# Conformer taps in twelve groups instead of three convolutions, and three groups of FFN taps a step on two sets of pads

## The edit

The 31 Conformer taps are cut into groups of 8, 8, 8 and 7, and a group is put behind every second tile of branch 0 (tiles 0, 2, ... 22), so that a block's convolution ends with tile 6, 14 or 22. The FFN has a second set of four pads, in the space of `merged`, used by steps 1, 3, 5 and 7; steps 1 to 8 run all taps of a block in one group, followed by the projections of the same block.

```diff
-CONF_GROUPS = [(0, 9), (9, 9), (18, 9), (27, 4)]
-CONF_AT = (2, 10, 18)
+CONF_GROUPS = [(0, 8), (8, 8), (16, 8), (24, 7)]
...
-        fpad = [amb(67584 + 3408 * i, 1704) for i in range(4)]
+        fpads = [[amb(o + 3408 * i, 1704) for i in range(4)] for o in (67584, 53952)]
...
+        def fset(q):
+
+            return q % 2 if q < 9 else 0
+
+        def pads_free(l, q, b):
+
+            if q < 2:
+                return ("fpadz%d" % q, l)
+            return ("cv_ps", l, q - 2 if q < 9 else q - 1, 0 if b == 0 else 2)
...
-                            if br == 0 and 3 * m + b in CONF_AT:
-                                conf_conv(l, CONF_AT.index(3 * m + b))
+                            if br == 0 and (3 * m + b) % 2 == 0:
+                                conf_taps(l, (3 * m + b) // 8, (3 * m + b) % 8 // 2)
...
+            def conf_taps(l, b, gi):
+
+                if gi == 0:
+                    w.wait_ge(("glu", l, 3, 0 if b == 0 else 2))
+                    for c in range(4):
+                        take_l("uc", l, c, b)
+                bs = [seqs(b, ps[:, bankL("uc", l, c, b), :]) for c in range(4)]
+                k0, n = CONF_GROUPS[gi]
+                w.wait_ge(("conf_dg", l, gi))
+                i = conv(bs, cdg[gi], lambda p, k: window(cpad[p], 15, 15, b, k), range(k0, k0 + n), gi == 0, gi == 3)
+                if gi == 3:
+                    i.then_inc(*M.up("uc_ps", l, b))
...
             def ffn_up_conv(l):
                 for q in range(12):
+                    if 0 < q < 9:
+                        for b in BLOCKS:
+                            ffn_taps(l, q - 1, b, 0, 3 if b == 0 else 9)
+                            up(l, q, b, range(4))
+                            if b == 0 and l == 0:
+                                mod_group(1, q)
+                        continue
...
             def ff_pads(l, q, b, ps_):
-                if q == 0:
-                    w.wait_ge(("fpadz", l))
-                elif b == 0:
-                    w.wait_ge(("cv_ps", l, q - 1, 0))
-                else:
-                    w.wait_ge(("cv_ps", l, q - 1, 2))
+                w.wait_ge(pads_free(l, q, b))
...
             def ffn(l):
                 for q in range(12):
+                    if 0 < q < 9:
+                        for b in BLOCKS:
+                            ff_gelu(l, q - 1, b)
+                            ff_pads(l, q, b, (0, 2))
+                        continue
...
                 load(2)
+                w.wait_ge(("wo_ps", l, 7, 2))
+                for p in range(4):
+                    i = zero(grid_borders(fpads[1][p]))
+                i.then_inc(*M.up("fpadz1", l))
```

More of the change, by code:

```diff
@@ L318, in program @@
         cpad = [amb(61504 + 3264 * i, 1626) for i in range(4)]
-        cdg = [amb(74560 + 2304 * i, 128 * n).rearrange("p (k n) -> p k n", k=n) for i, (_, n) in enumerate(CONF_GROUPS)]
+        cdg = [amb(74560 + 2048 * i, 128 * n).rearrange("p (k n) -> p k n", k=n) for i, (_, n) in enumerate(CONF_GROUPS)]
         tgs = [amf(82560 + 2048 * i, 512) for i in range(3)]
@@ L716, in ffn_taps @@
                 bs = [rows(b, ps[:, bankL("cv", l, q, r, b), :]) for r in range(4)]
-                i = conv(bs, dg[:, o + t0:o + t1, :], lambda p, tap: grid(fpad[p], b, *tap), taps[t0:t1], t0 == 0,
+                i = conv(bs, dg[:, o + t0:o + t1, :], lambda p, tap: grid(fpads[fset(q)][p], b, *tap), taps[t0:t1], t0 == 0,
                          t1 == len(taps))
@@ L1073, in ff_pads @@
             def ff_pads(l, q, b, ps_):
-                if q == 0:
-                    w.wait_ge(("fpadz", l))
-                elif b == 0:
-                    w.wait_ge(("cv_ps", l, q - 1, 0))
-                else:
-                    w.wait_ge(("cv_ps", l, q - 1, 2))
+                w.wait_ge(pads_free(l, q, b))
                 for p in ps_:
                     w.wait_ge(("up_ps", l, q, p, b))
-                    h.activation(out=grid(fpad[p], b, 1, 1), in_=rows(b, ps[:, bankF("up", l, q, p, b), :]),
+                    h.activation(out=grid(fpads[fset(q)][p], b, 1, 1), in_=rows(b, ps[:, bankF("up", l, q, p, b), :]),
                                  func=AF.Copy).then_inc(*M.up("ff_pad0", l, q, p, b))
@@ L1157, in act_program @@
                         gates(l, 0, m, (b,))
-                        if 3 * m + b in CONF_AT:
-                            conf_uc(l, CONF_AT.index(3 * m + b))
-                        if 3 * m + b == CONF_AT[0] + 3:
+                        if (3 * m + b) % 8 == 6:
+                            conf_uc(l, (3 * m + b) // 8)
+                        if 3 * m + b == 9:
                             conf_squares(l, 0)
@@ L1419, in ff_pads @@
             def ff_pads(l, q, b, ps_):
[L1420 to L1425, removed]
+                w.wait_ge(pads_free(l, q, b))
                 for p in ps_:
                     w.wait_ge(("up_ps", l, q, p, b))
-                    h.tensor_copy(out=grid(fpad[p], b, 1, 1), in_=rows(b, ps[:, bankF("up", l, q, p, b), :])
+                    h.tensor_copy(out=grid(fpads[fset(q)][p], b, 1, 1), in_=rows(b, ps[:, bankF("up", l, q, p, b), :])
                                   ).then_inc(*M.up("ff_pad1", l, q, p, b))
@@ L1444, in ffn @@
                 for q in range(12):
+                    if 0 < q < 9:
+                        for b in BLOCKS:
+                            ff_product(l, q - 1, b)
+                            ff_pads(l, q, b, (1, 3))
+                            if b == 0 and l == 0:
+                                mod_add(1, q)
+                        continue
                     if q:
@@ L1733, in pool_program @@
                 for p in range(4):
-                    i = zero(grid_borders(fpad[p]))
-                i.then_inc(*M.up("fpadz", l))
+                    i = zero(grid_borders(fpads[0][p]))
+                i.then_inc(*M.up("fpadz0", l))
                 ff_diag(l, 0)
```

## The computation

```python
za, zb = jnp.split(zc, 2, axis=-1)
uc = dwconv1d(za * jax.nn.sigmoid(zb), p["conf_dw_w"], p["conf_dw_b"], CONF_PAD)   # 31 taps, 512 channels
...
uf = h2 @ p["ffn_up"]                                                              # 5632 channels
uf = dwconv2d(uf.reshape(B, grid_rows, GRID_W, 2 * D_FF), p["ffn_conv_w"], p["ffn_conv_b"])   # 3x3; context: 3 taps
ff_a, ff_v = jnp.split(uf, 2, axis=-1)
x = x + g2 * ((jax.nn.gelu(ff_a) * ff_v) @ p["ffn_down"])
```

## Where the time went without the edit

| | |
|---|---|
| time, median of 3 runs | 2439.98 us (2387.69 to 2465.28) |
| the profiled execution's own time | 2395.36 us |
| span of the slowest core | 2393.7 us (all cores 2376.2 to 2393.7) |
| PE busy | 2149.3 us (90%), 20202 matmuls |
| PE weight loads busy | 1019.5 us (43%), 20456 |
| DVE, ACT, POOL busy | 1115.0, 958.3, 233.2 us |
| granted TensorE clock | 0.9 of full speed or more in all 40 slices but the last |
| chain that ended last | PE 79%, DVE 7%, issue 7%, ACT 4%, DMA 2% |
| line 510 (all tap matmuls): idle of PE before them, put down to "issue" | 129.6 us, 168 times |

### Profiler output for the unedited kernel

One profiled execution on the slowest core, in us unless ns is written; L12 is line 12 of the kernel. 1 busy time (PEld: TensorE's weight loads), 2 busy tenths in 40 slices (PEclk: granted clock), 3 DMA queues, 4 the chain that ended last, 5 costly groups with the idle time before them and its releaser, 6 DMA issues.

```text
span 2393.7 us, 49865 instructions; the slowest of 8 cores (2376.2 to 2393.7 us)
## 1 busy us (share of the span) xinstructions
PE 2149.3 (90%) x20202; PEld 1019.5 (43%) x20456; DVE 1115.0 (47%) x1485; ACT 958.3 (40%) x1415; POOL 233.2 (10%) x327
## 2 busy tenths in 40 slices
PE   1787988899999899999999878799999999999997
PEld 0333434444444444444443333344444444444444
DVE  2359982127655422322151999411656563232315
ACT  2678862233333422222155989223233252222211
POOL 2011210000001011111001012000000101111000
PEclk9999999999999999999999999999999999999998
DMA  9646561242463565446346034222334422322222
GB/s 204 89 54 87 76 93 20 37 62 34 61 153 46 71 72 72 73 75 89 49 128 84 8 51 61 37 37 42 48 54 124 76 49 39 53 37 33 37 31 106
DMA packets 163983, 158.57 MB, mean 66 GB/s; under 512 B 27952, under 2 KB 146096, under 8 KB 163760
## 3 DMA queue, kind: packets, MB, share of 16 engines
q0 software_dynamic: 146480, 123.05, 37.6%
q1 hardware_dynamic: 17280, 32.31, 4.3%
HBM read 265.79 MB, written 12.62 MB: 116 GB/s over the span
## 4 chain that ended last, share of the span: by engine, by line
PE 79%; DVE 7%; issue 7%; ACT 4%; DMA 2%; DVEq 0%; POOL 0%; ACTq 0%; POOLq 0%
PE ps L497 45%; PE ps L781 9%; PE ps L636 9%; PE ps L510 8%; PE ps L682 3%; DMA ws<-w_mod 2%; PE ps L541 1%; PE ps L601 1%; PE ps L600 1%; DVE X L1270 1%; DVE X L1296 1%; DVE AM L1251 1%; PE ps L557 1%; PE ps L478 1%; DVE X L1319 1%
## 5 line engine op out<-in xcount | busy, mean ns | idle before, releaser
L497 PE MATMUL ps<-hT,ws 128*128 128x512 bf16 x4997 | 1158.6, 382 | 63.8 <-issue 18.2
L497 PEld LDWEIGHTS ps<-hT,ws 128*128 128x128 bf16 x5184 | 498.6, 98 | 661.5 <-issue 93.9
L1019 ACT ACTIVATE AM<-ps,dpl 128x512 f32<-128x512 f32 x192 | 131.8, 687 | 402.9 <-PE ps L497 399.0
L636 PE MATMUL ps<-AM,ws 128*128 128x512 bf16 x950 | 239.9, 382 | 6.7 <-DVE AM L1341 6.2
L781 PE MATMUL ps<-AM,ws 128*128 128x512 bf16 (+1 forms) x1116 | 232.8, 367 | 9.9 <-issue 4.4
L1437 DVE SCALAR_TENSOR_TENSOR AM<-ps,ppt,AM 128x512 bf16<-128x512 f32 x132 | 93.0, 746 | 279.8 <-ACT AM L1092 279.8
L1092 ACT ACTIVATE AM<-ps,ppt 128x512 f32<-128x512 f32 x132 | 83.6, 684 | 328.1 <-PE ps L510 328.1
L1428 DVE CAST AM<-ps 128x512 bf16<-128x512 f32 x132 | 90.8, 689 | 167.4 <-PE ps L497 167.4
L781 PEld LDWEIGHTS ps<-AM,ws 128*128 128x128 bf16 x1144 | 112.4, 99 | 126.5 <-issue 13.2
L510 PE MATMUL ps<-AM,dg 32*32 32x512 bf16 x7680 | 139.0, 380 | 11.9 <-issue 10.5
L636 PEld LDWEIGHTS ps<-AM,ws 128*128 128x128 bf16 x960 | 94.4, 98 | 121.1 <-issue 9.3
(11 more groups left out here) (135 smaller groups left out, 2054.3 us busy)
## 6 DMA issues: line engine op xcount, KB each, us to landing
ws<-w_in POOLq DMA_DIRECT2D x32, 1024.0 KB, 11.6
ws<-w_mod POOLq DMA_DIRECT2D x24, 1024.0 KB, 11.9
ws<-ffn_up POOLq DMA_DIRECT2D x22, 1024.0 KB, 9.9
X<-xS SPq DMA_DIRECT2D x4, 2048.0 KB, 18.3
ws<-ffn_down POOLq DMA_DIRECT2D x8, 1024.0 KB, 10.2
xkeep<-X SPq DMA_DIRECT2D x3, 2048.0 KB, 7.3
X<-xkeep SPq DMA_DIRECT2D x3, 2048.0 KB, 16.9
X<-xP SPq DMA_DIRECT2D x2, 2048.0 KB, 15.0
```

Source lines behind the costliest of these rows:

```text
L497: i = h.matmul(out, lhsT=ws[:, k, jj * 128:(jj + 1) * 128], rhs=hT[:, k, cols(b)], start=k == 0, stop=k == 7)
L636: i = h.matmul(ps[:, i_, :], lhsT=lhs, rhs=rhs, start=k == 0, stop=k == nk - 1)
L1019: h.activation(out=tgs[s], in_=ps[:, bankF("g", l, br, m, b), :], func=AF.Tanh, bias=dcol(l, "hbg", br * 8 + m, 1), scale=0.5).then_inc(*M ...
```

## Measured

New time over old: 0.989, so faster.

The profiled execution of the changed kernel took 2365.21 us, against 2395.36 us before. Two of its four executions (2638.79 and 2667.37 us) fell into a state in which the cores of a die run slower whatever the kernel, so the comparison rests on the undisturbed ones: the ratio is 0.989, with a 95% interval of 0.9869 to 0.991, about 26 us less. The forecast of 2368 us holds.

A forecast was written before the change was run, and what follows sets the result against it. The prediction took TensorE to bound branch 0 and the FFN steps, with its losses at the tap groups. Terms of 23 + 13 - 9 = 27 us off 2395 us gave 2368 us, range 2342 to 2415 us.

The forecast's parts named there:

- The split of the Conformer convolutions: Branch 0: groups of 8, 8, 8 and 7 taps cost 8.6 us a convolution, 3.8 us less, times six: 23 us saved.
- Two tap groups fewer in 16 FFN steps: FFN: sixteen steps lose two tap groups each, at 0.40 us a group: 13 us saved.
- The FFN stalls: FFN tap groups: stalls change place rather than vanish; some of 56 long groups meet unrefilled instruction supply: 9 us lost, net.
- The sum for the FFN: FFN steps: 13 us saved by fewer tap groups, against 9 us charged for stalls.
- The second set of pads removes waits that cost PE hardly anything: FFN pads: the waits that the second set removes cost PE only 0.16 us.
- The way to a slower kernel: All 56 long tap groups meet a 1.44 us stall: 81 us against a gain of 36 us, giving 2440 us.
- The sum of 27 us: Whole kernel: 23 + 13 - 9 = 27 us off the profiled execution's 2395 us.

## Looking back

### Why the prediction was right

The main cause of the measured 26 us is the cut of the Conformer convolutions. With that part alone the kernel took 2367.6 us against 2391.2 us (ratio 0.9916), and with the FFN part alone 2391.4 us (0.9998). In branch 0 of both layers TensorE's idle fell from 24.3 to 1.2 us and the stage became 24.2 us shorter. The mechanism is the supply of instructions: in a run of 496 matmuls of some 16 ns each, a packet of 256 instructions was used up in 2.07 us, and the next was usable only 3.5 us after the one before. The stalls stood at the same matmuls on nearly all cores, 127 or 128 apart, which with their weight loads is one packet. When two groups of eight taps were run together again, runs of 256 and 240 matmuls, still spread over branch 0, the ratio went back to 1.0008.

Step by step:

- The split of the Conformer convolutions was priced at 23 us, as a stall for instructions taken away. Right in mechanism and size: 24.2 us. In four unbroken groups a convolution takes 7.6 us, where 8.6 us were priced, so the price was a little low, and the first group of layer 0 was still interrupted on five of the eight cores.
- Two tap groups fewer in 16 FFN steps were priced at 0.40 us a group, 13 us. The sign was right, the size a third too large: a step without stalls went from 26.83 to 26.22 us, 0.3 us a group, 10 us in all. The 0.40 us came from a trace in which the first projection behind each tap group has no record, so that the groups looked 0.2 us longer than they are. The Trainium skill, "TensorEngine Tiling (Array Packing)", section "Key Properties", says that a change of tiling mode drains TensorE; the 0.3 us a group agree with a price for each change, though no run here shows the drain itself.
- The FFN stalls were charged 9 us, net of the old ones. With 10 us for the groups and 7.4 us given by the stages the net is 2.6 us, so the charge was too large. It hides two opposite terms: in layer 1 the idle fell (7.7 to 4.8 us) and the stage gave 7.8 us; in layer 0 it rose (7.8 to 11.1 us) and the stage gave nothing. The prediction put the charge down to long groups alone. What decides is long groups under weight traffic: with an eighth of the modulation loads and the same instructions, layer 0's FFN took 302.6 us instead of 312.6 us. Of the 14 stalls of 2 us or more inside its tap groups, on eight cores, ten were also followed by granted clock 0.50; one of 2.26 us cost 1.6 us more in the projections behind it.
- The sum for the FFN was 13 - 9 = 4 us; its stages gave 7.4 us. With the FFN part alone the kernel showed no gain, within 7 us; on top of the cut convolutions it took some 6 us off the median core (2358.4 to 2352.2 us). Why it is worth so little alone is open.
- "The second set of pads removes waits that cost PE hardly anything" was right of the kernel before and missed what the set is for. On one set of pads the three-group order lost 4.5 us in layer 0 and 7.8 us in layer 1, with about 1 us of waiting for a PSUM bank in each step: the FFN gain of layer 1 was gone. The step took rows of 0.16 us for waits that were missing records.
- The way to a slower kernel, in which every one of the 56 long groups (24 of the Conformer, 32 of the FFN) meets a stall of 1.44 us, didn't come about: in layer 1 not one of the twelve Conformer groups was interrupted on any core, and a step's two nine-tap groups met less than half a microsecond on the mean there.

The sum of 27 us was right because its largest term was, and because the two FFN terms, 13 and 9 us, were both too large and offset each other in part; that offset was luck. So was the fit to a microsecond: the stages add up to 31.6 us, the mean core gained 30.2 us, and the slowest one, whose time counts, about 26 us.

### What to carry to other kernels

Where many matmuls of a few nanoseconds each follow one another, count them as instructions: here runs of 112 and 128 with their weight loads got through in 187 of 192 cases, 144 in 188 of 256, 240 and 256 in 8 of 96, and two tiles of 16 large matmuls between the runs were enough to catch up. Count what stands close ahead of a run as well: in the FFN steps before the change, 56 of 320 groups of 64 matmuls, 8 projections behind a group of 80, were interrupted, and none of the 320 groups of 80, 16 projections behind the group ahead of them. A cut cost 0.3 us here, and a stall that it avoids 1.4 us and more. The order with fewer, longer groups needed its buffers doubled as well; on one set of pads the wait moved from the instructions to the banks.

### What the runs showed of the hardware

- Instruction packets came 3.4 to 3.75 us apart while TensorE ran the first Conformer convolution with nothing else on the queues, and where it stopped was fixed by the place in the program: 15 of the 16 places of a stall in Conformer convolutions were the same on all eight cores.
- Stalls grow under weight loads: with the same TensorE instructions layer 0's FFN was idle 11.1 us with the modulation weights loaded whole, 5.2 us with an eighth of them.
- A stall in short matmuls can cost more than its length. After 4.56 us of idle eight projections took 3.59 us, against 1.90 us later; after 3.82 us seven took 3.19 us, against 1.67 us. In these stretches the granted clock was 0.50, the lower of its two levels (1.2 of 2.4 GHz), and 1.00 in the later ones. Not every stall does it: of the 25 shorter than 2 us inside the tap groups of layer 0's FFN one was followed by the lower level, of the 14 longer ones ten.
- On some cores the record of the first large matmul behind a run of small ones is missing, and the gap reads like a 0.16 us wait with a releaser named: the kernel before has 20202 matmul records on its slowest core, the changed one 20456, both beside 20456 weight loads.
